# Convolution quarters of eight channel groups, moved between the products of the gated linear unit

### Which function is being tuned?

```python
def conformer_conv_mixer(glu_in, b_glu, w_dw, b_dw, g_ln, b_ln, w_conv_out, b_conv_out):
    h = glu_in + b_glu
    u, gate = jnp.split(h, 2, axis=-1)
    u = u * jax.nn.sigmoid(gate)
    u = lax.conv_general_dilated(
        u, w_dw.reshape(CONV_WIDTH, 1, CONV_CHANNELS).astype(u.dtype),
        window_strides=(1,), padding=[(CONV_WIDTH - 1, 0)],
        dimension_numbers=('NWC', 'WIO', 'NWC'),
        feature_group_count=CONV_CHANNELS) + b_dw
    u = jax.nn.silu(layer_norm(u, g_ln, b_ln))
    return u @ w_conv_out + b_conv_out
...
h = rms_norm(x, g_pre_mix[l])
z = h @ w_in[l]
q, k, v, glu_in, z_ga, z_gc = jnp.split(z, ...)
```

### What does the change do?

The quarters of group c - 3, not of group c - 2, are convolved in the pass over group c, and each quarter stands behind one product of 512 tokens (and the transposes there). So groups 0 to 4 are convolved in the passes over groups 3 to 7, the pass over group 2 has no convolution, and three groups instead of two (5, 6 and 7) are convolved between the projection steps, one step behind each quarter. The convolution weights are built one group later, in the same places, and those of groups 6 and 7 between the projection steps. The squares stand behind each quarter, and GpSimd's store and sums follow one quarter behind the convolution. The sums are closed after 14 of the 20 projection steps, before after 11.

```diff
--- before.py
+++ after.py
@@ -392,13 +392,9 @@
         n = NSTEP[0]
         out = [("p", 0), ("p", 1)]
         k = 2
-        for c in (KC - 2, KC - 1):
+        for c in (KC - 3, KC - 2, KC - 1):
             for q in range(4):
                 out.append(("c", c, q))
-                if k < n:
-                    out.append(("p", k))
-                    k += 1
-            if c == KC - 2:
                 out.append(("p", k))
                 k += 1
         out.append(("s",))
@@ -526,10 +522,11 @@
                 n = self.halo_tile(c, q) if c < KC else None
                 if n is not None and n + 2 < 32:
                     power(n + 2)
-                if c >= 3:
-                    store_and_add(c - 3, q)
-        for q in range(4):
-            store_and_add(KC - 1, q)
+                m = 4 * (c - 3) + q - 1
+                if m >= 0:
+                    store_and_add(m // 4, m % 4)
+        for m in range(4 * (KC - 1) - 1, 4 * KC):
+            store_and_add(m // 4, m % 4)
 
     def pA_ht(self, n):
 
@@ -622,8 +619,8 @@
                 glu(c, tt)
                 if self.halo_tile(c, tt) is not None:
                     transposes(self.halo_tile(c, tt))
-            for q in range(4):
-                conv(c - 2, q)
+                if c >= 3 and tt >= 0:
+                    conv(c - 3, tt)
         for step in self.tail_order():
             if step[0] == "p":
                 if step[1] == 0:
@@ -703,8 +700,8 @@
                         self.pA_load(e, n + 6)
                     square(n + 3)
                     evac(n)
-            for q in range(4):
-                conv_evac(c - 2, q)
+                if c >= 3 and tt >= 0:
+                    conv_evac(c - 3, tt)
         e.wait_ge(*tk.at("xs", 31))
         for step in self.tail_order():
             if step[0] == "p":
@@ -822,12 +819,9 @@
                 if n is not None:
                     scale(n + 2)
                     evac(n)
-                if tt >= 0:
-                    self.pA_weights(e, c - 1, tt)
-            for q in range(4):
-                squares(c - 2, q)
-        for q in range(4):
-            self.pA_weights(e, KC - 1, q)
+                if c >= 3 and tt >= 0:
+                    self.pA_weights(e, c - 2, tt)
+                    squares(c - 3, tt)
         e.wait_ge(*tk.at("sq", 31))
         e.wait_ge(*tk.at("tr", 31))
         for step in self.tail_order():
@@ -835,6 +829,8 @@
                 self.p2_evac_vector(e, 0, step[1])
             elif step[0] == "c":
                 squares(step[1], step[2])
+                if step[1] + 1 < KC:
+                    self.pA_weights(e, step[1] + 1, step[2])
         e.wait_ge(*tk.at("acc_sum"))
         e.wait_ge(*tk.at("mean"))
         e.tensor_copy(out=self.rstd_s[:, :], in_=self.bank[7][64:128, 0:TP]).then_inc(*tk.inc("msq"))
```

### Where does the old version spend its time?

The page is one execution under the profiler, slowest core; times in us unless marked ns, Lnnn a source line. Parts: engine busy times, 40 slices in busy tenths (PEclk is TensorE's granted clock), DMA queues, the critical chain, the costliest instruction groups (busy, mean ns, idle before and its releaser), DMA issues.

```text
span 1404.0 us, 26376 instructions; the slowest of 8 cores (1393.7 to 1404.0 us)
## 1 busy us (share of the span) xinstructions
PE 1331.0 (95%) x9152; PEld 720.6 (51%) x9152; DVE 687.5 (49%) x972; ACT 562.0 (40%) x1087; POOL 404.4 (29%) x491
## 2 busy tenths in 40 slices
PE   3979999999999999999999999999999999999998
PEld 2445556665766765656544444444444444444443
DVE  4769983365566476466754444862211332211123
ACT  4635333376676587576731121631111222111111
POOL 3729993153154155132000000621100111000000
PEclk9989999999999999999999999999999999999999
DMA  9575542222224114173542211818844113444011
GB/s 244 180 182 165 129 132 66 65 67 64 62 51 117 29 48 98 42 144 103 151 113 39 31 16 31 240 19 155 157 76 76 60 46 69 78 79 76 16 60 60
DMA packets 59936, 127.52 MB, mean 91 GB/s; under 512 B 7184, under 2 KB 33824, under 8 KB 59680
## 3 DMA queue, kind: packets, MB, share of 16 engines
q0 software_dynamic: 24416, 56.14, 23.5%
q1 hardware_dynamic: 34096, 64.98, 13.9%
q10 hardware_dynamic: 1296, 4.72, 1.1%
HBM read 155.06 MB, written 22.63 MB: 127 GB/s over the span
## 4 chain that ended last, share of the span: by engine, by line
PE 81%; issue 4%; DVE 4%; ACT 3%; DMA 3%; POOL 3%; SPq 1%; DVEq 0%; ACTq 0%; POOLq 0%
PE ps L340 63%; PE ps L1713 8%; PE ps L1401 4%; PE ps L1135 2%; PE ps L1112 2%; DMA xin<-x_own 2%; POOL usum L502 1%; DMA u<-u_d 1%; DVE tmp L1312 1%; ACT P L1212 1%; PE ps L1702 1%; ACT lnd L1236 1%; DVE xsp L759 1%; SPq L439 1%; PE ps L1597 1%
## 5 line engine op out<-in xcount | busy, mean ns | idle before, releaser
L340 PE MATMUL ps<-h2T,wf 128*128 128x512 bf16 x1408 | 304.2, 379 | 0.0
L340 PEld LDWEIGHTS ps<-h2T,wf 128*128 128x128 bf16 x1408 | 137.8, 98 | 166.1
L340 PE MATMUL ps<-hT_own,wq 128*128 128x512 bf16 x768 | 183.2, 386 | 3.3 <-ACT qT L1188 2.7
L1763 DVE TENSOR_TENSOR aT<-sgf,ps 128x512 bf16<-128x512 f32 x88 | 60.5, 687 | 237.1 <-PE ps L340 237.1
L1312 DVE SCALAR_TENSOR_TENSOR tmp<-ps,bias 128x256 f32<-128x256 f32 (+3 forms) x296 | 134.7, 495 | 37.0 <-PE ps L1112 24.0
L1730 ACT ACTIVATE sgf<-ps 128x512 f32<-128x512 f32 x88 | 52.6, 598 | 245.0 <-PE ps L340 245.0
L1713 PE MATMUL ps<-wf,aT 128*128 128x512 bf16 x660 | 144.1, 379 | 0.0
L1212 ACT ACTIVATE P<-tmp 128x256 bf16<-128x256 f32 (+2 forms) x256 | 107.4, 465 | 82.1 <-DVE tmp L1312 80.7
L340 PE MATMUL ps<-hT_own,wglu 128*128 128x512 bf16 (+1 forms) x640 | 120.4, 342 | 6.9 <-DVE uT L779 4.4
L340 PE MATMUL ps<-hT_own,hT_halo 128*128 128x512 bf16 x512 | 116.6, 379 | 0.0
L340 PEld LDWEIGHTS ps<-hT_own,wq 128*128 128x128 bf16 x768 | 70.2, 99 | 88.4 <-issue 14.6
(11 more groups left out here) (150 smaller groups left out, 1827.5 us busy)
## 6 DMA issues: line engine op xcount, KB each, us to landing
wf<-w_f POOLq DMA_DIRECT2D x55, 512.0 KB, 5.8
wq<-w_qkv POOLq DMA_DIRECT2D x12, 768.0 KB, 8.3
xin<-x_own SPq DMA_DIRECT2D x16, 512.0 KB, 11.2
x<-x_own SPq DMA_DIRECT2D x16, 512.0 KB, 17.0
y<-x SPq DMA_DIRECT2D x15, 512.0 KB, 2.6
bias<-bias SPq DMA_DIRECT2D x12, 512.0 KB, 7.2
xin<-x_halo ACTq DMA_DIRECT2D x9, 512.0 KB, 5.9
u_d<-uT SPq DMA_DIRECT2D x8, 520.0 KB, 4.7
```

The lines of the kernel that those rows point to most:

```text
L340: ins = e.matmul(out, l, r, start=(start and i == 0), stop=(stop and i == len(pairs) - 1))
L1763: e.tensor_tensor(out=self.aT[:, j, qq * 512:(qq + 1) * 512], in0=self.sgf[n % 2][:, :], in1=self.bank[self.p6_pair(n) + 1][:, :], op=ALU. ...
```

### How fast was the old version?

| what | value |
|---|---|
| time, median of 3 runs | 1405.36 us (1404.02 to 1405.82) |
| the profiled execution's own time | 1405.56 us |
| its span on core 1, the slowest | 1404.0 us |
| spans of the 8 cores | 1393.7 to 1404.0 us |
| mean granted TensorE clock, core 1 | 0.991 |
| TensorE busy with matmuls | 1331.0 us, 95% of the span |
| VectorE busy | 687.5 us, 49% |
| ScalarE busy | 562.0 us, 40% |
| GpSimd busy | 404.4 us, 29% |
| chain that ended last: TensorE / VectorE / ScalarE / DMA / GpSimd | 81% / 4% / 3% / 3% / 3% |

### What was expected?

TensorE was taken to set the pace where the change acts, waiting in two places. Gains of 4.0 + 0.9 + 3.9 = 8.8 us, all on the path, gave 1396.6 us, between 1392.5 and 1402.0 us.

### Faster or slower?

Slower: a run takes 0.51% more time than it did.

The changed kernel takes 1411.82 us, the median of 4 runs (1410.70 to 1412.95). The kernel before takes 1404.69 us over the 4 runs on the same chip. The ratio is 1.0051, with a 95% interval of 1.0035 to 1.0067. So the change made the kernel slower, by about 7 us. In some executions one half of the chip is disturbed and they take from some 20 to over 200 us more; the ratios and intervals here leave them out, while the medians hold them. The profiled execution took 1411.22 us, and its slowest core, core 7, has a span of 1409.7 us.

A forecast was written before the change was run, and what follows sets the result against it.

The forecast's parts named there:

- The step that failed: Passes over groups 3, 4, 5 and 7: of TensorE's 7.04 us of idle time, 3.9 us go and 3.1 us stay.
- The slow matmuls: The 40 matmuls behind the first wait, 6.66 us against 4.80 us later: about half of 1.86 us comes back, 0.9 us.
- The wait for group 0's copy: TensorE's 9.43 us idle ahead of the first convolution: work moved into it takes about 4.0 us, some 5.4 us stay.
- The tail: Projection steps: a third group only changes places with them, and group 7's reload has about 15 us; no cost.
- The strongest way to a slower kernel: Passes over groups 3 to 5: VectorE and GpSimd slow each other, 14 us against under 9 gained, about 1410 us; slower: 0.07.

### Why was the prediction wrong?

The forecast was 1396.6 us, 8.8 us faster; the measured time is 1411.8 us, 7 us slower.

- **The main cause.** The squares and sums at every step make VectorE and GpSimd hold each other up, so VectorE hands over its GLU products late and TensorE waits. With only the squares, the stores and the sums put back behind the pass, the kernel went from 0.51% slower than before to 0.26% faster: about 11 of the 16 us by which the spread quarters are slower than the same quarters in one piece. With GpSimd's additions left out in both kernels, the change was a gain of 0.34%. The size of each engine's work did not change; when the two meet did.
- **The step that failed** was the term by which, of 7.04 us of TensorE's waits in the passes, 3.9 us would go and 3.1 us stay. It rested on "the work of VectorE and GpSimd per pass stays the same". The instructions did stay the same, but their durations did not: two of the scalings at the pass over group 4 took 4.15 and 4.16 us instead of 1.28 us, where one did before, the median square rose from 0.41 to 1.38 us, and VectorE was busy in that pass for 26.19 us instead of 23.56 us. The waits for VectorE grew to 12.9 us on the slowest core, where 3.1 us were to stay.
- **What the forecast left out** is what the four quarters in one piece did at the boundary of a pass. TensorE's products alternate between two pairs of banks, so the first of a pass waits until VectorE has read the last 512 tokens of the pass before, and the 32 columns of history take one turn of them for 0.4 us of matmuls. With four quarters behind them VectorE had about 5 us for its product (the 4.8 us of 40 matmuls and the 0.4 us of history); with one quarter it has about 1.1 + 0.4 us. With GpSimd's additions left out, so that nothing held VectorE up, 4.6 us of boundary waits were still there, and none in the old order.
- **The slow matmuls** were forecast to fall from 1.9 to 1.0 us, as a shorter wait for group 0's copy would give half of them back. This term failed too. Behind that wait alone they are 2.2 us, though it is shorter, and 4.2 us more stand behind two boundary waits of 3.5 us, where the granted clock was 0.68 and 0.56 in the next product; 6.4 us in all.
- **The wait for group 0's copy** was forecast to fall from 9.43 to some 5.4 us. It fell to 6.01 us, and over the eight cores from 6.3 to 1.3 us on average, with five cores that do not wait at all. The mechanism was right, and so was the size but for a new wait of 1.4 us ahead of the product that was put there. Between the slowest cores of the two kernels, that wait and a copy that landed 2.1 us later (at 96.46 us, not 94.36 us) left a gain of 2.0 of the 4.0 us forecast.
- **The tail** was forecast to cost nothing. It held: the only wait in it is 1.06 us at its first step, for VectorE, and group 7's reload is waited for on no core.
- **The strongest way to a slower kernel** named the mutual hold-up of VectorE and GpSimd, at 14 us against 9 us gained and 1410 us in all. It is what happened, within 2 us, and it had been given a chance of 0.07. That it came so near is in part luck: it priced the hold-up at 14 us, where putting squares and sums back gave 11 us, and it did not name the banks, which stand with it in the 16 us lost. The kernel before showed both engines busy for 23.56 and 22.94 of 23.80 us in one pass, and single scalings of 1.28 us that took 4.17 us; that was reason for a much higher chance.
- **The later group by itself** gained, though the forecast did not price it apart: with the quarters in one piece one group later, and three groups in the tail, the kernel took 1396.36 us, 0.66% under the kernel before. The change put two things together, of which one gains 9 us and the other loses 16 us.

By the Trainium skill, page "SBUF — State Buffer", section "Who interferes with whom", a VectorE instruction with at most one input in SBUF and outside its two-port modes is not held up by GpSimd. The trace agrees: the GLU products stayed at 1.11 to 1.15 us each, while squares, scaling and weights, all with two inputs in SBUF, stretched. One input alone does not spare an instruction: the mask on the history's 32 columns, which reads one tensor in SBUF, took up to 2.07 us, and 0.23 us each time without the additions. Whether it ran in a two-port mode, no run here shows.

What stays open: of the 5.6 us between the spread quarters with squares and sums behind the pass and the one-piece order (0.9974 against 0.9934), the runs don't say how much is the boundary and how much the wait for group 0's copy (3.68 us on the slowest core of the one, none on the other, whose slowest core waits 3.39 us for a product of VectorE's that waits for a store). Nor was it tried whether the squares at every step or GpSimd's stores and sums one quarter behind do the harm alone; all were put back together.

### What carries over to other kernels?

Before work of two engines is interleaved more finely, look at which of their instructions get longer when they meet, and ask whether the new order makes them meet at every step; equal work is not equal time. A bunch of matmuls that looks like a bubble for others may be what hides a neighbour's latency where a rotation of buffers takes a short turn, so find out what the moved piece stood in front of. And when a change has two parts, price each by itself: here the one was worth 9 us and the other cost 16 us.

### What did the runs show of the hardware?

```profile
115.71 4.15 DVE L756 SCALAR_TENSOR_TENSOR xsp<-xin,stat,gbc 128x1024 bf16<-128x1024 f32 x1
...
116.47 1.18 POOL L498 TENSOR_TENSOR usum<-cst,usum 128x512 f32<-128x512 bf16 x1
...
117.59 1.17 POOL L498 TENSOR_TENSOR usum<-csq,usum 128x512 f32<-128x512 bf16 x1
...
124.00 1.28 DVE L756 SCALAR_TENSOR_TENSOR xsp<-xin,stat,gbc 128x1024 bf16<-128x1024 f32 x1
124.11 2.18 POOL L498 TENSOR_TENSOR usum<-csq,usum 128x512 f32<-128x512 bf16 x1
```

- So VectorE's busy share is no measure of its work: in the pass over group 4 it was busy for 26.19 us with GpSimd's additions, and for 17.86 us with the same instructions but without the additions.
- On core 7 of the changed kernel the granted clock was 0.68 and 0.56 in the product behind idle stretches of 3.48 and 3.49 us (sixteen matmuls in 5.16 and 6.24 us instead of 3.62 us, a mean between the two levels of 1.2 and 2.4 GHz), and 1.00 behind one of 2.09 us (3.61 us). A wait of 3.5 us thus cost 5.0 and 6.1 us. The length of the stretch alone does not decide it: on core 3 of the same execution a wait of 2.07 us was followed by a product at 0.67 (5.30 us), and on core 4 one of 3.25 us by a product at 1.00 (3.61 us).
- The wait for group 0's copy differs from core to core by more than most changes here are worth: 1.9 to 10.1 us on the eight cores of the kernel before. The four cores where it is over 8 us have spans of 1401.9 to 1404.0 us, the four others of 1393.7 to 1401.5 us.
